# A decoder block on eight cores: conv gates made beside the output product, silus in runs of eight, and some attention differences on GpSimd

**Profiler page.** The page is one execution under the profiler, slowest core; times in us unless marked ns, Lnnn a source line. Parts: engine busy times, 40 slices in busy tenths (PEclk is TensorE's granted clock), DMA queues, the critical chain, the costliest instruction groups (busy, mean ns, idle before and its releaser), DMA issues.

```text
span 2155.3 us, 29265 instructions; the slowest of 8 cores (2097.8 to 2155.3 us)
## 1 busy us (share of the span) xinstructions
PE 1544.9 (72%) x10334; PEld 717.4 (33%) x10472; DVE 1255.4 (58%) x961; ACT 804.4 (37%) x1173; POOL 223.3 (10%) x341
## 2 busy tenths in 40 slices
PE   3676887888868755665565444545488999998998
PEld 2333343433433422233223111222233444443443
DVE  2896997888978755675665554775342233232212
ACT  4542343433424457766877710210012122122111
POOL 3201001000010111111102110100011110010000
PEclk9677998999989976887778676877799999999999
DMA  6467989787796786579656479988877534244230
GB/s 146 97 99 86 135 140 132 112 119 105 128 131 94 133 138 129 115 118 145 122 114 120 99 168 116 149 215 203 292 202 219 167 147 156 88 157 166 80 136 39
DMA packets 487485, 294.18 MB, mean 136 GB/s; under 512 B 401952, under 2 KB 438944, under 8 KB 479152
## 3 DMA queue, kind: packets, MB, share of 16 engines
q1 hardware_dynamic: 353920, 199.49, 41.4%
q0 software_dynamic: 93744, 59.25, 19.3%
q10 hardware_dynamic: 39680, 33.57, 5.7%
HBM read 200.50 MB, written 63.96 MB: 123 GB/s over the span
## 4 chain that ended last, share of the span: by engine, by line
PE 46%; DMA 16%; issue 12%; DVE 10%; ACT 10%; SPq 5%; ACTq 1%; POOL 1%; DVEq 0%; POOLq 0%
PE pp L1426 13%; PE pp L1489 7%; PE pp L1472 7%; PE pp L1476 6%; SPq L771 4%; DMA aT<-aw 4%; PE pp L1379 3%; DVE om L1142 3%; DMA ycs<-ycs_d 3%; DVE aw L1151 3%; DMA gt_d<-sgl 2%; PE pp L1316 2%; DMA h<-x 2%; PE pp L1448 2%; ACT L1071 2%
## 5 line engine op out<-in xcount | busy, mean ns | idle before, releaser
L1142 DVE TENSOR_TENSOR_SCAN om<-om,ones 128x144 f32<-128x144 f32 (+15 forms) x256 | 617.3, 2443 | 102.6 <-ACT om L978 102.3
L978 ACT ACTIVATE om<-pp 128x832 f32<-128x832 f32 (+12 forms) x352 | 294.2, 840 | 591.9 <-PE pp L1316 346.2
L1151 DVE TENSOR_TENSOR aw<-om 128x144 bf16<-128x144 f32 (+15 forms) x256 | 321.1, 1295 | 16.5 <-DMA aT<-aw 16.4
L1426 PE MATMUL pp<-uT,gaw 128*128 128x512 bf16 x486 | 157.7, 471 | 71.7 <-ACT sgl L1012 47.6
L1265 DVE TENSOR_TENSOR hT<-pp,sl 128x512 bf16<-128x512 f32 x88 | 60.2, 690 | 238.4 <-PE pp L1476 207.6
L1472 PE MATMUL pp<-u2T,wsl 128*128 128x512 bf16 x688 | 174.1, 396 | 32.6 <-DVE hT L1265 28.0
L1426 PE MATMUL pp<-uT,wq 128*128 128x512 bf16 (+1 forms) x550 | 142.9, 403 | 51.1 <-ACT sgl L1012 15.8
L1426 PE MATMUL pp<-uT,wsl 128*128 128x512 bf16 (+1 forms) x618 | 136.9, 361 | 49.5 <-DVE ubf L1182 19.6
L1476 PE MATMUL pp<-u2T,wsl 128*128 128x512 bf16 x690 | 168.3, 384 | 0.7
L1316 PE MATMUL pp<-kp,qp 64*128 64x416 bf16 (+12 forms) x704 | 131.3, 375 | 43.6 <-ACT om L978 43.6
L1426 PE MATMUL pp<-ycs,wco 128*128 128x512 bf16 x247 | 76.0, 450 | 111.0 <-DMA ycs<-ycs_d 70.6
(11 more groups left out here) (102 smaller groups left out, 1615.4 us busy)
## 6 DMA issues: line engine op xcount, KB each, us to landing
wsl<-wffin_bf SPq DMA_DIRECT2D x44, 1024.0 KB, 4.9
gt_d<-sgl ACTq DMA_DIRECT2D x64, 256.0 KB, 3.1
wsl<-wo_bf SPq DMA_DIRECT2D x16, 1024.0 KB, 7.0
wffin_bf<-w_ffn_in POOLq DMA_DIRECT2D x22, 512.0 KB, 13.9
xt<-x SPq DMA_DIRECT2D x16, 512.0 KB, 7.1
y_d<-ys ACTq DMA_DIRECT2D x32, 256.0 KB, 5.1
yg<-y_d POOLq DMA_DIRECT2D x16, 512.0 KB, 5.7
gcL<-gt_d POOLq DMA_DIRECT2D x32, 256.0 KB, 4.9
```

The lines of the kernel that those rows point to most:

```text
L978: e.activation(out=om[s][:, :, b + off:b + off + w], in_=ppv(n % 2)[:, :, 0:w], func=AF.Sigmoid, scale=-0.125).then_inc(om_done, 1)
L1142: e.tensor_tensor_scan(out=keys, data0=keys, data1=ones1[:, 0:1].to_broadcast([128, n]), initial=1.0, op0=ALU.mult, op1=ALU.mult).then_inc ...
L1151: e.tensor_tensor(out=aw[u % 3][:, h, b:E], in0=om[u % 3][:, h, b + 1:E + 1], in1=om[u % 3][:, h, b:E], op=ALU.subtract).then_inc(mu_done, 1)
L1426: ins = e.matmul(bank(bb)[:, :n], w[:, kc, ws], src[:, kc, us], start=kc == 0, stop=kc == KC - 1)
```

**Starting point.**

| what | value |
|---|---|
| time, median of 3 runs | 2144.12 us (2136.66 to 2190.68) |
| the profiled execution | 2156.81 us, span 2155.3 us on the slowest core |
| spans of the eight cores | 2097.8 to 2155.3 us |
| mean granted TensorE clock, by core | 0.860 to 0.876 of full speed |
| TensorE, VectorE, ScalarE, GpSimd busy | 72%, 58%, 37%, 10% of the span |

**Task.**

```python
def conformer_conv(u_glu, dw_w, dw_b, ln_g, ln_b, w_out):
    a, gate = jnp.split(u_glu, 2, axis=-1)
    u = a * jax.nn.sigmoid(gate)
    y = depthwise_conv(u, dw_w, width=31) + dw_b
    y = jax.nn.silu(layer_norm(y, ln_g, ln_b))
    return y @ w_out
...
# stick-breaking attention, per head and block of 128 queries
    z = q @ k.T / 8
    sp = jnp.where(mask, jax.nn.softplus(z), 0.0)
    r = lax.cumsum(sp, axis=3, reverse=True)
    a = jnp.exp(jnp.where(mask, z - r, -jnp.inf))
    out = a @ v
...
# the block: L = 16 + 2048 rows, D = 1024, 16 heads of 64, D_FF = 2816
    u = rms_norm(h, pre_mix_g)
    p = u @ w_in                       # glu (2048), q, k, v, gates (2 x 1024)
    gates = jax.nn.sigmoid(p[..., o4:] + gate_b)
    g_conv, g_attn = jnp.split(gates, 2, axis=-1)
    y_conv = conformer_conv(p_glu, ...)
    y_attn = stick_breaking_attention(q, k, v) @ w_attn_out
    mix = (g_conv * y_conv + g_attn * y_attn) @ w_o
    h = h + rms_norm(mix, post_mix_g)
    u = rms_norm(h, pre_ffn_g)
    a, b = jnp.split(u @ w_ffn_in, 2, axis=-1)
    h = h + rms_norm((jax.nn.silu(a) * b) @ w_ffn_out, post_ffn_g)
```

**Patch.** The silus of a layer norm group were eight items of the plan, dealt out in two lots of four; now they are one item, and they run back to back. Of the 64 gate jobs the layer norm stage keeps the 32 of the attention's gates, with three buffers of their own (sgt). The 32 of the convolution's gates (gc) move into the stage of the output product, one block of four ahead of it, and stay in SBUF (sgc), where VectorE multiplies them with the product in place. The output product now goes in eight blocks (four slices of 128 output channels by one group of 512 columns), with weights in four slots, each loaded when it comes free, and ycs read eight times instead of four. The evictions of the fifth bank for the layer norm wait in VectorE's order until scans over 1400 keys have been placed. The difference of the second head of units 1, 5, 9, ... (32 of the 256 differences) runs on GpSimd.

```diff
-    return {"LC": 0.3, "LQ": 0.3, "LS": 0.05, "GAP": 1.0}.get(el[0], 0.0)
+    return {"LC": 0.3, "LQ": 0.3, "LS": 1.0, "GAP": 1.0}.get(el[0], 0.0)
...
+        if c + 1 == KC:
+            s += [("GL", 8), ("GL", 9)]
...
-    gates = [("gt", f, g) for f in range(16) for g in range(4)]
+
+    gates = [("gt", f, g) for f in range(8, 16) for g in range(4)]
 
     def gate():
+        if not gates:
+            return []
         job = gates.pop(0)
         return pieces_of(job) + ([("GL", job[1] + 2)] if job[2] == 3 and job[1] + 2 < 16 else [])
 
-    s = [("GL", 0), ("GL", 1), ("LL", 0), ("LL", 1), ("LL", 2)] + gate() + gate()
+    s = [("LL", 0), ("LL", 1), ("LL", 2)]
+    for _ in range(4):
+        s += gate()
     for b in range(NG + 2):
-        n = max(0, len(gates) - 3 * max(0, NG + 1 - b))
         if 2 <= b:
-            s += [("LS", b - 2, c) for c in range(4)]
-        if b < NG:
-            s += [("LC", b), ("LQ", b)]
-        s += gate() if gates else []
-        if 2 <= b:
-            s += [("LS", b - 2, c) for c in range(4, 8)]
+            s.append(("LS", b - 2))
             if b + 1 < NG:
                 s.append(("LL", b + 1))
         if b < NG:
-            s += pieces_of(("ls", b))
-        for _ in range(min(len(gates), 2 + (n > 2))):
-            s += gate()
+            s += [("LC", b), ("LQ", b)]
+        s += gate()
         if 1 <= b <= NG:
             s += pieces_of(("lb", b - 1))
-        s += [] if gates else [("GAP",)]
-    while gates:
-        s += gate()
+        if b % 4:
+            s += gate()
+        if b < NG:
+            s += pieces_of(("ls", b))
+        if b == NG - 1:
+            assert not gates
+            s += [("GW", f) for f in range(4)]
+        if b == NG:
+            s += [("CW", 0), ("CW", 1), ("GAP",)]
     return s
 
 
 def co_script():
 
-    s = [("CL", 0)] + [("RL", n) for n in range(4)] + [("GAP",)] * 6
-    for g in range(4):
-        for f in range(KC):
-            s += pieces_of(("co", g, f))
-        if g < 3:
-            s += [("CL", g + 1)] + [("GAP",)] * 6
+    s = [("CL", 0), ("CW", 2), ("CW", 3)]
+    for n in range(4):
+        s += pieces_of(("gc", n, 0))
+    for blk in range(8):
+        hh, g = blk // 4, blk % 4
+        co = [("co", g, 4 * hh + j) for j in range(4)]
+        h2, g2 = (blk + 1) // 4, (blk + 1) % 4
+        nxt = [pieces_of(("gc", 4 * h2 + j, g2)) for j in range(4)] if blk < 7 else [[]] * 4
+
+        def output(j):
+            return pieces_of(co[j]) + ([("CW", 4 + j)] if blk == 3 else [])
+
+        def gate(j):
+            return nxt[j] + ([("GW", 4 + j)] if blk == 2 else [])
+
+        s += output(0) + output(1) + gate(0) + output(2) + gate(1) + output(3)
+        if blk < 7:
+            s.append(("CL", blk + 1))
+        s += gate(2) + gate(3)
     return s
 
...
-            n = 8 * job[1] + job[2]
-            if 1 <= n <= 28:
-                plan.append(("RL", n + 3))
+
+    def scanned(u):
+
+        work[0] += nkeys(u)
+        while pend5 and (pend5[0][0][0] not in ("ls", "lb") or work[0] - pend5[0][1] >= 1400):
+            flush5()
...
+    sgt = [sb("sgt%d" % i, [128, 512], F32, RG + 18432 + 2048 * i) for i in range(3)]
...
-    wco = sb("wco", [128, KC, D], BF16, RG)
-    ycs = sb("ycs", [128, KC, 512], BF16, RG + 16384)
-    gcL = [sb("gcL%d" % i, [128, 512], F32, RG + 24576 + 2048 * i) for i in range(4)]
+    wco = [sb("wco%d" % i, [128, KC, 128], BF16, RG + (4096, 6144, 0, 2048)[i]) for i in range(4)]
+    ycs = sb("ycs", [128, KC, 512], BF16, RG + 8192)
+    gcw = [sb("gcw%d" % i, [128, KC, 128], BF16, RG + (18432, 20480, 22528, 28672)[i]) for i in range(4)]
+    sgc = [sb("sgc%d" % i, [128, 512], F32, RG + (30720, 16384, 24576, 26624)[i]) for i in range(4)]
...
+        def on_pool(u, h):
+            return h == 1 and u % 4 == 1
+
+        def weights_ready(e, u, h):
+
+            n = sum(1 for v in range(u + 1) for k in range(2) if (v, k) <= (u, h) and on_pool(v, k))
+            e.wait_ge(mu_done, 2 * u + h + 1 - n)
+            if n:
+                e.wait_ge(mg_done, n)
...
+                elif kind == "CW":
+                    f = it[1]
+                    if f < 4:
+                        e.wait_ge(silu_done, NG - 2 if f < 2 else NG)
+                    else:
+                        e.wait_ge(f5_mm, mm_n[("co", 3, f - 4)])
+                    e.dma_start(out=wco[f % 4][:], in_=wslab(w_conv_out[:, 128 * f:128 * f + 128])).then_inc(ld_wco[f % 4], 16)
                 elif kind == "CL":
-                    g = it[1]
-                    if g == 0:
+                    blk = it[1]
+                    g = blk % 4
+                    if blk == 0:
+                        e.wait_ge(silu_done, NG - 1)
+                        e.wait_ge(f5_mm, mm_n[("ls", NG - 1)])
+                    else:
+                        e.wait_ge(f5_mm, mm_n[("co", (blk - 1) % 4, 4 * ((blk - 1) // 4) + 3)])
+                    if blk < 4:
                         for i in range(2):
-                            e.wait_ge(st_ycs[i], 16 * NG // 2)
-                            e.wait_ge(st_sg[i], 16 * sg_stores[i])
-                        for hf in range(2):
-                            e.dma_start(out=wco[:, 4 * hf:4 * hf + 4, :],
-                                        in_=w_conv_out[512 * hf:512 * hf + 512, :].rearrange("(kc p) f -> p kc f", p=128)).then_inc(ld_wco, 16)
-                    else:
-                        e.wait_ge(f5_mm, mm_n[("co", g - 1, KC - 1)])
+                            e.wait_ge(st_ycs[i], 16 * 2 * (g + 1))
                     e.dma_start(out=ycs[:], in_=ycs_d[g]).then_inc(ld_ycs, 16)
-                elif kind == "RL":
-                    n = it[1]
-                    g, f = n // 8, n % 8
-                    if n >= 4:
-                        e.wait_ge(st_t1[n % 4], 16 * (n // 4))
-                    e.dma_start(out=gcL[n % 4][:], in_=gt_d[g, :, f, :]).then_inc(ld_rg[n % 4], 16)
+                elif kind == "MU" and on_pool(it[1], it[2]):
+                    u, h = it[1], it[2]
+                    b = E - nkeys(u)
+                    if u >= 3:
+                        e.wait_ge(tr[u % 3], 32 * (u // 3))
+                    e.wait_ge(sc_done, 2 * u + h + 1)
+                    e.tensor_tensor(out=aw[u % 3][:, h, b:E], in0=om[u % 3][:, h, b + 1:E + 1], in1=om[u % 3][:, h, b:E],
+                                    op=ALU.subtract).then_inc(mg_done, 1)
...
-                        e.wait_ge(mu_done, 2 * u - 4)
+                        weights_ready(e, u - 3, 1)
...
+                    elif jk == "gc":
+                        _, f, g = job
+                        f4, m = f % 4, 4 * (f // 4) + g
+                        if m:
+                            e.wait_ge(st_t1[f4], 16 * m)
+                        elif f >= 2:
+                            e.wait_ge(st_ycs[f % 2], 16 * NG // 2)
...
-                    G, c = it[1], it[2]
+                    G = it[1]
                     e.wait_ge(ev5, ev_n[("lb", G)])
-                    if G >= 2 and c == 0:
+                    if G >= 2:
                         e.wait_ge(st_ycs[G % 2], 16 * (G // 2))
-                    e.activation(out=yst[G % 2][:, c, :], in_=yg[G % 3][:, c, :], func=AF.Silu,
-                                 scale=ln_g(c), bias=ln_b(c)).then_inc(silu_done, 1)
+                    for c in range(KC):
+                        ins = e.activation(out=yst[G % 2][:, c, :], in_=yg[G % 3][:, c, :], func=AF.Silu,
+                                           scale=ln_g(c), bias=ln_b(c))
+                    ins.then_inc(silu_done, 1)
 
...
+                    if on_pool(u, h):
+                        continue
...
-                        n = 8 * g + f
+                        f4 = f % 4
                         e.wait_ge(f5_mm, mm_n[job])
-                        e.wait_ge(ld_rg[n % 4], 16 * (n // 4 + 1))
-                        e.tensor_tensor(out=gcL[n % 4][:], in0=bank(5)[:, :], in1=gcL[n % 4][:], op=ALU.mult).then_inc(ev5, 1)
+                        e.wait_ge(ev6, ev_n[("gc", f, g)])
+                        e.tensor_tensor(out=sgc[f4][:], in0=bank(5)[:, :], in1=sgc[f4][:], op=ALU.mult).then_inc(ev5, 1)
...
-                            if piece == 0 and f == 0:
-                                e.wait_ge(ld_wco, 32)
-                                e.wait_ge(ld_ycs, 16 * (g + 1))
-                            w, ws, src, us = wco, slice(128 * f, 128 * f + 128), ycs, slice(0, 512)
+                            if piece == 0:
+                                if g == 0:
+                                    e.wait_ge(ld_wco[f % 4], 16 * (f // 4 + 1))
+                                if f % 4 == 0:
+                                    e.wait_ge(ld_ycs, 16 * (4 * (f // 4) + g + 1))
```

More of the change, by code:

```diff
@@ L165, in make_plan @@
     plan = []
-    pend6, pend5, stores = [], [], []
+    pend6, pend5, stores, work = [], [], [], [0]
     def flush6():
@@ L170, in flush6 @@
         waiting = [x[0] for x in stores]
```

(116 more changed lines are left out.)

19 lines of the change are left out of this document (9 added, 10 removed).

**Outcome.** Run time went down by 7.2%.

The changed kernel takes 0.928 of the time of the kernel before (95% interval 0.920 to 0.936): 1977.35, 1980.84 and 1995.81 us, against 2136 to 2144 us before. In two more of its runs (2112.47 and 2094.16 us) one die showed a lower granted clock, 0.80 to 0.82, and such runs are left out of every comparison here. That is 154 us less of 2140 us; about 90 us (2144 to 2055) were forecast.

The account below looks back on a forecast made before the run. It took both stages, about 760 to 1500 us, to be held by waits and plan order, not necessary work. Gains of 45, 45 and 5 us less 5 us gave 90 us, from 2144 to about 2055 us, range 1990 to 2110.

Parts of the forecast that it names:

- 45 us for silus and fewer gates in the layer norm stage together: Layer norm stage: 45 us of gain counted on the path, out of 90 + 23 us removed.
- 90 us of table loads: ScalarE, layer norm stage: sixteen silu runs need about 32 loads instead of 99, some 70 fewer, saving 90 us.
- 23 us of waits: Layer norm stage: half of the 45.5 us in which gates waited for stores goes, as half the gates leave.
- 45 us for filling the output stage: Output stage: 45 us of gain counted out of TensorE's 111 us standing, since the filling is moved work.
- 111 us of idle TensorE: Output stage: TensorE stood 70.6 us for ycs and 39.5 for the returned gate; 115 us of gate matmuls fill most.
- The 5 us set against the gain for silu runs: Counted against the gain: 5 us, because silu runs hold the score sigmoids for 5 us at a time.
- The differences on GpSimd: 32 differences take about 43 us from VectorE, some 20 us in these stages, of which 5 us counted as gain.
- The way to a slower kernel: GpSimd's waits delay differences, so transposes and scans come late; 4 us for each of 32 eats everything, giving 2165 us.

**Why the prediction was wrong.**

**The main cause of the outcome.** The kernel became 7.2% faster (0.928 of the time before, interval 0.920 to 0.936), some 154 us, through two parts that add up. The larger is the new place of the 32 convolution gates, together with the output stage rebuilt for them and a third buffer for the gates' stores: with these alone the kernel took 0.953 of the time before (0.944 to 0.962), some 100 us less. The other is the silus in one run: alone 0.970 (0.962 to 0.978), 64 us less. Their product, 0.953 x 0.970 = 0.924, is the whole result. The prediction had the direction and both parts right, but 2055 us with a range from 1990 to 2110 us was too slow; the kernel runs at about 1985 us.

**The step that failed: how much of what was removed or moved lay on the path.** The forecast took 45 us for silus and fewer gates in the layer norm stage together, out of 90 us of table loads and 23 us of waits, and 45 us for filling the output stage, out of 111 us of idle TensorE. The 45 of 90 + 23 and the 45 of 111 were given no working. Divided by their shares, the silus were put at some 36 us and measured 64, and the gates at some 54 us and measured 100. The profile before had no second full engine behind the one that was relieved: VectorE stood at 70.7 of 110 and 55.7 of 100 us in the two stages and at 93.9 of 110 in the stage beside them.

- *Silus.* The runs took table loads from about 100 to 30, 90 us of ScalarE as forecast. With the same 70 scans in the layer norm stage it shrank from 510 to 450 us when only this was changed; the whole kernel took 64 us less. Undone in the full change, 57 loads or 73 us came back and cost some 48 us. So two thirds to nearly three quarters of the freed time counted. ScalarE's sigmoids feed the scans, and VectorE's idle time before scans, put down to them, is 102.3 us before and 56.6 us with this change alone. The 5 us set against the gain for silu runs that hold up the score sigmoids are inside the 64 us and were not measured by themselves. The Trainium skill, ScalarE: Activation LUTs, section "What ACT_TABLE_LOAD costs", has about 1283 ns for a load and a drain of about 1380 ns beside it for each switch; the trace agrees with the first, 1283 ns, and shows no time for the second: a load at 1021.21 us of the kernel before was followed by a sigmoid of 0.84 us at 1022.50 us, and that by the next load at 1023.35 us.
- *The gates' move.* It was taken for fewer waits in one stage and filler in another. Each microsecond of scans took 2.89 us of the layer norm stage before and 2.86 with the gates moved and the silus as before, where ScalarE was busy 285.6 of 351 us. But the plan deals a fixed order over the attention's units, so with fewer jobs the stage also held fewer scans and became shorter. The kernel before with the 32 gates left out altogether took 0.965 of its time (0.960 to 0.971): some 75 us of the 100 come from the jobs' absence there. And it took no less than with the jobs done in the output stage, 0.953 (0.944 to 0.962): with the rebuilt stage and the third buffer in the balance, the moved jobs cost nothing. The output stage, whose TensorE waited 111 us, does them in 266 us instead of 240 (246 with all of the change) and carries 118 us of scans where it carried 80, so each of these costs 2.26 us of the stage and not 2.99. Neither the scans that went with the jobs nor the jobs' own time in the layer norm stage was in the sum. That the rebuilt output stage is faster by its form, apart from the gates in it, was not tested. The Trainium skill, Perfetto Trace Analysis, section "Optimization Strategy", says that interleaving regimes that have different most-contended engines may help; ScalarE was the busiest engine in the layer norm stage (359 of 510 us) and VectorE in the output stage (143 of 240 us), and the move brought 4.7%.
- *Waits for the stores.* Half of 45.5 us was counted among the 23 us. A third buffer alone took these waits to 7.7 us and brought 0.6% (ratio 0.9939, 0.9891 to 0.9986), some 13 us, a third of what they fell by. This step was not the failing one.
- *The differences on GpSimd.* 5 us of gain were forecast, out of 43 us taken off VectorE, some 20 of it in these stages. Alone they brought nothing (1.0024, 0.9989 to 1.0058), and the changed kernel with all differences on VectorE was not slower (0.914, 0.904 to 0.923). The 43 us were wrong even as VectorE's own time: its differences fell by 31 us, 321.1 to 290.0, and its scans rose by 29 us, 617.3 to 646.2.
- *The way to a slower kernel*, GpSimd late for differences by its waits for silus and weights, did not come about: ScalarE waited for GpSimd's differences three times, 6.4 us in all. Its 2165 us also don't follow from its own terms: 32 differences at 4 us are 128 us, and 2055 + 128 is 2183.

The later evictions of the layer norm were not run alone. With the silus dealt out as before, the changed kernel took 0.951 of the time before with them and the differences on GpSimd, and 0.953 without both: together they bring nothing that the runs show.

**What to carry to other kernels.**

Where no engine is full over a stage, and a neighbouring stage shows how fast the same engines can go, don't halve what is removed without a reason: of 90 us of table loads 64 counted here. But ask for each wait what stands behind it: of 38 us of waits for stores 13 counted. Where a fixed order spreads one long chain (here the scans) over several stages, look at the stages' length for each microsecond of that chain beside their length, and check that the chain's own instructions kept their duration. Work moved out of a stage takes part of the chain with it, and in a stage that waits it can be free: here 32 jobs moved cost no more than the same jobs left out. Before giving elementwise work to GpSimd, add up VectorE's other instructions too, as they may take back all that was given.

**What the runs showed of the hardware.**

- In the kernel before with 32 differences on GpSimd, VectorE's scans and GpSimd's subtractions, both with operands in SBUF, didn't overlap where they met: a scan of 3.91 us took 7.13 us, standing until GpSimd had finished, and a GpSimd difference of 3.19 us took 5.88 us behind a scan. VectorE's own differences stood too: one of 1.63 us took 3.69 us. The Trainium skill, SBUF — State Buffer, section "SBUF: two separate sides", has it that the port pair the two engines share is an exclusive lock, held for the whole instruction, for a VectorE operation with two SBUF inputs against a GpSimd operation that reads SBUF. The trace agrees; that the scan's second input (a column of ones, repeated) makes it such an operation is an inference.
- GpSimd's difference takes 3.19 us for 1808 keys where VectorE's took 2.03 us in the same kernel.
- TensorE's granted clock rose with the filled stages: 0.73 to 0.89 in the output stage and 0.77 to 0.81 in the layer norm stage, and the output product's matmuls went from 450 to 434 ns. These are means over stretches of mixed levels. How much of the gain they carry wasn't separated, but TensorE's busy time over the whole kernel fell only from 1544.9 us (with some 1% of the matmuls missing in that trace) to 1525.3 us.
- The DMA share is now 0.93 to 0.94 in both stages, where it was 0.69 and 0.84. Whether that is the next limit wasn't tried.
